# The head stage of a two-layer attention and retention backbone: heads normed in place and rotated later, rope tables spread on the chip, input on the weight queue

### Which function is being tuned?

```python
# two layers: attention, then retention; each followed by a squared-ReLU MLP; one final RMS norm
m = silu(cond) @ w_mod[i] + b_mod[i]            # six shift, scale and gate vectors of a layer
h = rms_norm(x, norm_g[i, 0]) * (1 + scale) + shift
# layer 0, the stage that the change touches:
qkv = h @ w_qkv                                 # 8 query heads, 2 key heads, 2 value heads of 128
q = rms_norm(q, q_norm); k = rms_norm(k, k_norm)
q, k = axial_rope(q), axial_rope(k)             # latent tokens alone
o = softmax(q k^T / sqrt(128)) v                # latent queries read cached and latent keys
x = x + gate * (o @ w_o)

def axial_rope(x):      # rows of 64 tokens: one half of a head turns with the row, one with the column
    ang = stack([rows * freqs, cols * freqs])
    return stack([x1 * cos(ang) - x2 * sin(ang), x2 * cos(ang) + x1 * sin(ang)])
```

### What does the change do?

Sine and cosine tables are no longer loaded whole (0.5 MB each). A table of 64 KB is loaded ahead of the input, and ScalarE and VectorE spread it by broadcast copies into the weight slot that the last modulation group has left. That slot goes back to the weights when the last head is rotated.

The inputs of blocks 1 and 2 are issued by GpSimd, on the queue of the weights: the second block behind the second projection weights, the third behind the third. Before, the sync engine issued them once the first and second projection weights had landed.

Heads are normed into the places of `qT` and `kT` themselves, in place of a ring of four buffers, and rotated there. The table `rope` says at which step a head is rotated: steps 3 to 28, in place of three steps behind its projection.

Squares, scaling and modulation of the first norms of blocks 1 and 2 are shared among ScalarE, VectorE and GpSimd, where ScalarE had the squares and the modulation; their scaled inputs for block 1 get places of their own. Value projections move. Two modulation groups that were filled into the head stage move to attention (eight groups there, from six). The first six score steps use one pair of PSUM banks, and the last heads more banks.

```diff
-    early = [("mod", 0, hb) for hb in (4, 5)]
-    mods = [("mod", 0, hb) for hb in range(6, 12)]
+    mods = [("mod", 0, hb) for hb in range(4, 12)]
...
-    P.stream = front + [("q", b) for b in range(3)] + early + mods + [("wo", 0), ("wo", 1)] + mlp_blocks(0, extras0) \
+    P.stream = front + [("q", b) for b in range(3)] + mods + [("wo", 0), ("wo", 1)] + mlp_blocks(0, extras0) \
...
-    add("tab")
...
+    for n, b in enumerate(front):
         P.ensure(b)
         add("mod", b, P.bank.next())
         P.release(b)
-    add("x2")
+        if n in (1, 2):
+            add("loadx", n)
+    G["tabslot"] = P.free.pop(0)
     add("nmd", 0, tuple(range(8)))
-
-
+    add("tables")
+
+
+
+    rope = {3: 0, 4: 1, 5: 2, 10: 3, 11: 8, 12: 9, 13: 4, 14: 5, 15: 6, 16: 7, 19: 10, 20: 11, 21: 12, 22: 18, 23: 19,
+            24: 13, 25: 14, 26: 15, 27: 16, 28: 17}
+    order = [rope[s] for s in sorted(rope)]
+    G["rope"] = order
     extra = {s: [] for s in range(40)}
-    for i, s in enumerate((6, 7, 8)):
-        extra[s].append(("nsq", 1, ((0, 1, 2), (3, 4, 5), (6, 7))[i]))
-    for i in range(4):
-        extra[13 + i].append(("nsq", 2, (2 * i, 2 * i + 1)))
-    for t, s in ((1, 8), (2, 17)):
-        extra[s].append(("nstat", t))
-        pieces = []
-        for kcs in ((0, 1, 2), (3, 4, 5), (6, 7)):
-            pieces += [("nxr", t, kcs), ("nmd", t, kcs)]
-        extra[s + 1] += pieces if t == 1 else pieces[:4]
-        if t == 2:
-            extra[s + 2] += pieces[4:]
+    extra[5].append(("nsq", 1, tuple(range(8))))
+    extra[7].append(("nstat", 1))
+    for i, s in enumerate((13, 14, 15)):
+        extra[s].append(("nsq", 2, ((0, 1, 2), (3, 4, 5), (6, 7))[i]))
+    extra[16].append(("nstat", 2))
+    for t, ss in ((1, (8, 8, 8)), (2, (17, 17, 18))):
+        for kcs, s in zip(((0, 1, 2), (3, 4, 5), (6, 7)), ss):
+            extra[s] += [("nxr", t, kcs), ("nmd", t, kcs)]
     extra[8].append(("cache",))
-    for i, s in enumerate((9, 10, 11, 12, 14, 15, 16, 18, 20, 21, 22, 23)):
+    for i, s in enumerate((8, 8, 9, 9, 11, 13, 15, 17, 20, 21, 22, 23)):
         extra[s].append(("v", i))
-    for i, s in enumerate((12, 21)):
-        extra[s] += [("drain",), ("spread", early[i])]
     extra[23].append(("rebank",))
     extra[24].append(("release", ("q", 0)))
     extra[28].append(("release", ("q", 1)))
     extra[30].append(("release", ("q", 2)))
+    extra[max(rope) + 1].append(("tabsdone",))
...
-    scores, outs = Ring([0, 2]), Ring([4, 5, 6])
+    scores, outs = Ring([0]), Ring([4, 5, 6])
...
-        if 0 <= s - 4 < 20:
-            add("qk4", s - 4, G["rbank", s - 4])
-        if 0 <= s - 3 < 20:
-            G["rbank", s - 3] = aux.next()
-            add("qk3", s - 3, G["rbank", s - 3])
+        if s - 1 in rope:
+            add("qk4", rope[s - 1], G["rbank", rope[s - 1]])
+        if s in rope:
+            G["rbank", rope[s]] = aux.next()
+            add("qk3", rope[s], G["rbank", rope[s]])
...
-                main.items = [4, 5, 6]
-                aux.items = [7]
-                P.drain()
+                main.items = [4, 2, 3]
+                aux.items = [5, 6, 7]
+            elif e[0] == "tabsdone":
+                P.held[G["tabslot"]] = "tabs"
+                P.release_slot(G["tabslot"])
...
+    scores.items = [0, 2]
     ahead = 6
     count = 0
-    stride = (4 * (len(micro) - ahead) + 3 * ahead) // 8
+    stride = (4 * (len(micro) - ahead) + 3 * ahead) // 9
...
+    tabs = wsl[:, G["tabslot"], :].bitcast(F32)
+    cosT, sinT = tabs[:, 0:1024], tabs[:, 1024:2048]
...
-            dve = t == 0 and kc % 2 == 1
+            dve = kc % 2 == 1 if t == 0 else kc in (1, 4, 6)
         else:
             dve = kc in ((1, 4, 7) if t == 2 else (3,))
         return (NMD if dve else NMA), (l, wn, t, kc)
 
     def sq_ready(l, wn, part, kc):
-        if (l, wn, part) == (0, 0, 0):
-            return (NSQA, NSQD, NSQP, NSQD)[kc % 4], (l, wn, part, kc)
+        if (l, wn) == (0, 0):
+            return ((NSQA, NSQD, NSQP, NSQD)[kc % 4] if part == 0 else (NSQP, NSQD, NSQA, NSQD, NSQP, NSQD, NSQP, NSQA)[kc]), (l, wn, part, kc)
         return NSQA, (l, wn, part, kc)
+
+    def xr_ready(t, kc):
+
+        return (NXP if kc in ((2, 5) if t < 2 else (2, 5, 7)) else NXD), (0, 0, t, kc)
+
+    def xr_place(t, kc):
+        if t == 2:
+            return ntm[kc % 5]
+        return (bf(kc * 2048, 1024) if t == 0 else bf(kc * 3072 + 1024, 1024)).bitcast(F32)
+
+    def head_place(i):
+
+        t, h = i // 10, QK_HEAD(i)
+        return qT[:, h, tsl(t)] if i % 10 < 8 else kT[:, h, 512 + t * 512:512 + (t + 1) * 512]
+
+    rope_at = {i: n for n, i in enumerate(G["rope"])}
...
-                mm(ps[:, bk, :], PTb[:], qn[:, i % 4, :], start=True, stop=True).then_inc(QKT.of(i), 1)
+                mm(ps[:, bk, :], PTb[:], head_place(i), start=True, stop=True).then_inc(QKT.of(i), 1)
...
+            elif kind == "tables":
+                act.wait_ge(TAB, 0)
+                act.wait_ge(PMOD, ("mod", 0, 3))
+                ac(sinT[0:64].rearrange("p (r c) -> p r c", c=64), ropetab[0:64, 64:80].unsqueeze(2).broadcast_to([64, 16, 64]), AF.Copy)
+                ac(sinT[64:128].rearrange("p (r c) -> p r c", c=64), ropetab[64:128, 64:128].unsqueeze(1).broadcast_to([64, 16, 64]), AF.Copy).then_inc(SINT.of(0), 1)
...
+            elif kind == "tables":
+                dve.wait_ge(TAB, 0)
+                dve.wait_ge(PMOD, ("mod", 0, 3))
+                cp(cosT[0:64].rearrange("p (r c) -> p r c", c=64), ropetab[0:64, 0:16].unsqueeze(2).broadcast_to([64, 16, 64]))
+                cp(cosT[64:128].rearrange("p (r c) -> p r c", c=64), ropetab[64:128, 0:64].unsqueeze(1).broadcast_to([64, 16, 64])).then_inc(COST.of(0), 1)
...
-                if t < 2:
-                    if i >= 4:
-                        dve.wait_ge(QKT, i - 4)
-                        dve.wait_ge(QKC, i - 4)
-                    dst = qn[:, i % 4, :]
-                elif gcol == 0:
-                    dst = qT[:, h, tsl(2)]
+                if t < 2 or gcol == 0:
+                    dst = head_place(i)
...
+            elif kind == "loadx":
+                t = a[0]
+                nc.gpsimd.dma_start(out=xT[:, t], in_=d_xT[:, t]).then_inc(XIN[t].of(0), 16)
...
-                tt(t1[i % 3], qn[:, i % 4, :], cosT[:, tsl(t)], ALU.mult).then_inc(QKC.of(i), 1)
+                pool.wait_ge(COST, 0)
+                if n >= 3:
+                    pool.wait_ge(*roped(G["rope"][n - 3]))
+                tt(t1[n % 3], head_place(i), cosT[:, tsl(t)], ALU.mult).then_inc(QKC.of(i), 1)
...
+                dma(out=ropetab[:], in_=d_tab[:, :]).then_inc(TAB.of(0), 16)
...
-            elif kind == "tab":
-                b = ("mod", 0, 3)
-                sp.wait_ge(SLOT[slot[b]], b)
-                dma(out=cosT, in_=d_cosA[:, :]).then_inc(TABC.of(0), 16)
-                dma(out=sinT, in_=d_sinA[:, :]).then_inc(TABS.of(0), 16)
-
-            elif kind == "x2":
-                for t in (1, 2):
-                    b = ("q", t - 1)
-                    sp.wait_ge(SLOT[slot[b]], b)
-                    dma(out=xT[:, t], in_=d_xT[:, t]).then_inc(XIN[t].of(0), 16)
```

More of the change, by code:

```diff
@@ L107, in release, with release_slot @@
         self.prefetch()
+    def release_slot(self, s):
+        self.free.append(s)
+        self.prefetch()
     def pops(self, n):
@@ L173, in make_plan @@
     add("nxr", 0, tuple(range(8)))
-    for b in front:
+    for n, b in enumerate(front):
         P.ensure(b)
@@ L262, in make_plan @@
             P.ensure(QK_BLOCK(s))
-            P.pops(7)
             add("qk0", s, main.next())
@@ L550, in program @@
     d_w1 = din("w1", [2, 8, 128, 4096]); d_w2 = din("w2", [2, 8, 128, 4096])
-    d_cosA = din("cosA", [128, 1024]); d_sinA = din("sinA", [128, 1024]); d_PT = din("PTm", [128, 128])
+    d_tab = din("tab", [128, 128]); d_PT = din("PTm", [128, 128])
     d_rcs = din("rcs", [128, 2048]); d_rconst = din("rconst", [128, 1028])
@@ L589, in program @@
     maskt = nc.alloc_sbuf_tensor("maskt", [128, 4, 384], F32)
+    ropetab = nc.alloc_sbuf_tensor("tab_sb", [128, 128], F32)
     smallt = nc.alloc_sbuf_tensor("smallt", [128, 4, 24], F32)
@@ L607, in program @@
     P24 = bf(41088, 12288)
-    cosT, sinT = f32(49280, 1024), f32(53376, 1024)
+    tabs = wsl[:, G["tabslot"], :].bitcast(F32)
+    cosT, sinT = tabs[:, 0:1024], tabs[:, 1024:2048]
     scr = f32(57472, 2048)
-    qn = bf(65664, 2048).rearrange("p (i n) -> p i n", i=4)
+    qn = bf(65664, 1024).rearrange("p (i n) -> p i n", i=2)
     rq3, t1c = f32(69760, 512), f32(71808, 512)
@@ L614, in program @@
     t1 = [tmr[:, 0, :], tmr[:, 1, :], t1c]
-    t2 = [tmr[:, 2, :], f32(41088 + 4096, 512)]
+    t2 = [tmr[:, 2, :], f32(65664 + 2048, 512)]
     ntm = [scr[:, 0:512], scr[:, 512:1024], maskf[:, 0:512], maskf[:, 512:1024], maskf[:, 1024:1536]]
@@ L650, in sig @@
         return Signal(nc, name, table, step)
```

(91 more changed lines are left out.)

5 lines of the change are left out of this document (removed).

### What does the profiler show before the change?

The page is one execution under the profiler, slowest core; times in us unless marked ns, Lnnn a source line. Parts: engine busy times, 40 slices in busy tenths (PEclk is TensorE's granted clock), DMA queues, the critical chain, the costliest instruction groups (busy, mean ns, idle before and its releaser), DMA issues.

```text
span 1310.8 us, 22042 instructions; the slowest of 8 cores (1306.6 to 1310.8 us)
## 1 busy us (share of the span) xinstructions
PE 1220.1 (93%) x7570; PEld 639.5 (49%) x7570; DVE 730.6 (56%) x1257; ACT 544.7 (42%) x829; POOL 154.2 (12%) x248
## 2 busy tenths in 40 slices
PE   1678899899999999999999999999999999999997
PEld 0234466654444444444456666666444444444445
DVE  3266333346566567655575546464665566655647
ACT  1467888846412211122564545454562211122133
POOL 3145100000000000000003232323000000000000
PEclk8789999999999999999999999999999999999999
DMA  9951733400664335555110413223236232231104
GB/s 176 224 101 33 121 74 66 81 18 14 150 117 78 66 65 94 100 97 97 33 33 16 98 36 79 50 64 74 58 65 111 54 62 52 45 65 33 33 8 186
DMA packets 20700, 99.20 MB, mean 76 GB/s; under 512 B 3184, under 2 KB 6256, under 8 KB 10992
## 3 DMA queue, kind: packets, MB, share of 16 engines
q0 software_dynamic: 11696, 75.01, 32.4%
q1 hardware_dynamic: 8896, 22.77, 5.2%
HBM read 161.24 MB, written 11.53 MB: 132 GB/s over the span
## 4 chain that ended last, share of the span: by engine, by line
PE 83%; DVE 5%; DMA 4%; ACT 4%; issue 3%; POOL 0%; DVEq 0%; ACTq 0%; SPq 0%; POOLq 0%
PE ps L958 26%; PE ps L970 19%; PE ps L938 11%; PE ps L984 6%; PE ps L901 4%; PE ps L878 3%; DMA xT<-xin 3%; PE ps L998 2%; PE ps L1010 2%; DMA wsl<-wqkv 2%; PE ps L829 2%; ACT arena L1103 1%; PE ps L948 1%; DVE arena L1342 1%; DVE xT L1350 1%
## 5 line engine op out<-in xcount | busy, mean ns | idle before, releaser
L1103 ACT ACTIVATE arena<-ps 128x512 f32<-128x512 f32 (+1 forms) x328 | 248.9, 772 | 477.3 <-PE ps L958 433.3
L958 PE MATMUL ps<-hT,wsl 128*128 128x512 bf16 x1536 | 337.7, 379 | 0.0
L1350 DVE SCALAR_TENSOR_TENSOR xT<-ps,modT,xT 128x512 f32<-128x512 f32 (+1 forms) x392 | 284.8, 738 | 94.4 <-PE ps L938 64.1
L970 PE MATMUL ps<-arena,wsl 128*128 128x512 bf16 x1152 | 256.7, 378 | 0.0
L1342 DVE TENSOR_TENSOR arena<-arena 128x512 bf16<-128x512 f32 x192 | 131.9, 691 | 198.8 <-ACT arena L1103 198.8
L958 PEld LDWEIGHTS ps<-hT,wsl 128*128 128x128 bf16 x1536 | 148.4, 98 | 178.3
L970 PEld LDWEIGHTS ps<-arena,wsl 128*128 128x128 bf16 x1152 | 106.5, 97 | 127.0
L938 PE MATMUL ps<-arena,wsl 128*128 128x512 bf16 (+1 forms) x640 | 127.5, 358 | 0.0
L784 PE MATMUL ps<-scT,wsl 128*128 128x2 bf16 x640 | 104.3, 165 | 0.0
L938 PEld LDWEIGHTS ps<-arena,wsl 128*128 128x128 bf16 x640 | 62.4, 98 | 60.5 <-issue 0.5
L984 PE MATMUL ps<-hT,wsl 128*128 128x512 bf16 x384 | 89.2, 379 | 1.3 <-DVE tmr L1342 1.3
(11 more groups left out here) (124 smaller groups left out, 1133.0 us busy)
## 6 DMA issues: line engine op xcount, KB each, us to landing
wsl<-w POOLq DMA_DIRECT2D x32, 1024.0 KB, 8.1
wsl<-w_mod POOLq DMA_DIRECT2D x24, 1024.0 KB, 11.0
wsl<-wr POOLq DMA_DIRECT2D x8, 1024.0 KB, 8.2
xT<-xin SPq DMA_DIRECT2D x3, 2048.0 KB, 19.7
yT<-xT SPq DMA_DIRECT2D x8, 512.0 KB, 3.0
wsl<-wqkv POOLq DMA_DIRECT2D x3, 1024.0 KB, 25.0
ns<-rsr SPq DMA_DIRECT2D x11, 256.0 KB, 5.2
wsl<-wo POOLq DMA_DIRECT2D x2, 1024.0 KB, 8.5
```

The lines of the kernel that those rows point to most:

```text
L958: ins = mm(ps[:, bk, :], w8(("w1", l, g))[:, kc, oc * 128:(oc + 1) * 128], hT[:, kc, tsl(t)], start=kc == 0, stop=kc == 7)
L970: ins = mm(ps[:, bk, :], w4(("w2", l, g))[:, kc, oc * 128:(oc + 1) * 128], h1[:, G["units", l, g, t], kc, :], start=kc == 0, stop=kc == 3)
L1103: return nc.scalar.activation(out=out, in_=in_, func=func, **kw)
L1350: return nc.vector.scalar_tensor_tensor(out=out, in0=in0, scalar=scalar, in1=in1, op0=op0, op1=op1)
```

### How long did it take before?

| | before |
|---|---|
| median of 3 runs | 1311.61 us (1311.53 to 1311.76) |
| profiled execution | 1311.96 us; span of its slowest core 1310.8 us |
| TensorE matmuls | 1220.1 us busy, 93% of the span |
| VectorE | 730.6 us, 56% |
| ScalarE | 544.7 us, 42% |
| GpSimd | 154.2 us, 12% |
| chain that ended last | TensorE 83%, VectorE 5%, DMA 4%, ScalarE 4%, issue 3% |

### Faster or slower?

Slower: a run takes 0.61% more time than it did.

The changed kernel takes 1319.96 us (median of 4 runs) against 1311.68 us before: ratio 1.0061, 95% interval 1.0048 to 1.0075. It is slower by about 8 us, where 18.5 us less were forecast.

The account below looks back on a forecast made before the run. TensorE was taken to pace the head stage from about 46 us, with holes from the second block's input DMA and the third block's norm. 14 + 6 - 1.5 = 18.5 us gave 1293 us, range 1284 to 1304.

Parts of the forecast that it names:

- 14 us for the earlier input: Head stage, second block: head 11 starts at about 75 us instead of 89.94, some 14 us earlier.
- a landing 10 us earlier: Input transfer of the second token block: there at about 58 us instead of 68.
- Its norm, on three engines, then ends while the first block's last heads and four v groups run.: Second block's norm: finished behind TensorE's remaining first-block work, so head 11 starts at about 75 us.
- Another 4 to 8 us: Head 11 to the last score step before attention outputs: 4 to 8 us saved by ScalarE's relief and more auxiliary banks.
- The way to the other side: Start of attention 3 us later through delayed third projection block, later rotations and one score bank pair: 1315 us; slower 0.04.
- The third item it named: Head stage: the input, in line with the weights, delays the third projection block; part of the 1315 us case.
- two modulation groups more in attention: Attention, TensorE nearly full: two groups moved in at some 0.8 us each cost 1 to 2 us.
- 14 us of gain: Term of the sum for the head stage: head 11 starting some 14 us earlier through the earlier input.
- 6 us of gain: Term of the sum for head 11 to the attention outputs, expected at another 4 to 8 us.
- the cost of 1.5 us: Term of the sum for the two modulation groups moved into attention, put at 1 to 2 us.

### Why was the prediction wrong?

**The main cause.** The forecast was 1293 us, 18.5 us less than before; the kernel took 1319.96 us, some 8 us more. The kernel became 0.61% slower mainly because the squares, scalings and modulations of the second and third block's norms were shared among ScalarE, VectorE and GpSimd. VectorE and GpSimd slow each other down, and VectorE's queue, where the work now stands, also holds the copies that free PSUM banks for TensorE. With these shares put back, and nothing else but the squares of one block spread over three steps, the kernel took 1315.18 us for 1319.96; the ratio to the kernel before went from 1.0061 to 1.0015, which is about 6 of the 8 us (the two intervals leave some 2 us either way).

**Slowed engines, of those 6 us.** With GpSimd's pieces given to VectorE, eleven instructions more on a queue already long, the kernel was faster: 1317.01 us, ratio 1.0034, about 3.5 us. A scaling of VectorE takes 0.68 us with GpSimd quiet, and 1.30 to 1.76 us beside it; GpSimd's own scalings took 1.27 to 1.78 us. The gain arose around the third block's norm: the first head of the second block came only 0.4 us earlier, the last one 3.8 us. What is left, about 2.5 us, goes with the return of squares and modulations to ScalarE, which brought that first head 3.1 us forward (87.7 to 84.6 us). That it is the length of VectorE's queue which costs this was not tried apart.

The Trainium skill, "SBUF — State Buffer", section "SBUF: two separate sides", says that VectorE and GpSimd share one pair of SBUF ports, taken for a whole instruction: by a GpSimd operation, or by a VectorE operation in a two-port mode or, against a GpSimd operation that reads SBUF, one with two inputs in SBUF. This case agrees on two of three: the scaling, with two inputs in SBUF, went from 0.68 us to as much as 1.76 us, and VectorE's norm of a head, which reads one of its two tensors from PSUM, stayed at 0.74 us beside GpSimd's squares. The modulation, with one input in SBUF, went from 0.53 us to 1.19 us and more; by that rule it would have to run in a two-port mode, and no run here shows whether it does.

**The step that failed first: 14 us for the earlier input.** The prediction had head 11, the second of the second block, start 14 us earlier. It argued from the 21.91 us that the chain of waits gives to that block's input, and from a landing 10 us earlier. The landing was right: estimated at about 58 us, it came at 57.2. The size was not: in the mean of eight cores head 11 started 1.9 us earlier (86.3 for 88.3), and 3.2 us on the slowest ones. A piece of the chain lasts from the issue of a transfer to its landing, whatever the engines do meanwhile. ScalarE, which needed the input first, had heads to work on and was idle for 2.62 us. With the steps in that order, an earlier landing alone could give it no more. With shares, rotations and banks put back and the input still on the weight queue, head 19, the last of the second block, came 2.8 us earlier than before (122.2 for 125.0, mean of eight cores), attention 2.4 us earlier, and the kernel took 1311.31 us, ratio 0.9991 (0.9981 to 1.0001).

**"Its norm, on three engines, then ends while the first block's last heads and four v groups run."** It did not. Its squares came at 60 us, its sum at 65.45, and its last piece at 79.5 us, 9 us of scaling and modulation in one chain on VectorE; TensorE waited 5.4 us for a copy that stood behind it. The prediction put the price of VectorE and GpSimd at work together at nothing, and gave no reason for it, though in the kernel before one of the second block's scalings had taken 1.65 us beside GpSimd, for 0.68 us alone.

**"Another 4 to 8 us" from ScalarE's relief and more banks at the end.** The prediction took this off the time from head 11 to attention. From the start of head 11 to the first attention output the changed kernel takes 78.8 us, the kernel before 70.0 (means of eight cores): 8.8 us the other way. Put back one after another, the norm shares took this stretch to 75.8 us, the rotations to 73.6 and the banks to 70.8. Behind head 19 it takes 38.5 us, for 33.2; most of these 5.3 us is work that the late rotations moved there, since with the norm shares back the stretch took 41.3 us with late rotations and 36.9 with early ones, and 33.6 with the old banks as well. Putting the old banks back took the median from 1314.33 to 1311.31 us, so the new banks were a cost and not a gain. Whether ScalarE's relief helped is open: with the norms shared the stretch is 2.8 us shorter beside late rotations (38.5 for 41.3), and no shorter beside early ones (36.8 for 36.9).

**The way to the other side was named, with a wrong main cause.** The prediction held that late rotations and one pair of score banks could bring attention 3 us late, 1315 us. The banks cost about that, 3.0 us between the two medians, but score pair and head banks were put back together. The late rotations were no cost: early ones made the changed kernel slower (1326.03 us), and with the norm shares put back they made no difference (ratios 1.0015 late, 1.0010 early). The third item it named, third projection weights delayed by the input ahead of them, did not come about: TensorE waited for projection weights only once, at the first block, 5.7 us for 5.5 before.

**Right in size:** two modulation groups more in attention were put at 1 to 2 us; attention went from 116.5 to 117.9 us, mean of eight cores. The later stages kept what the head stage lost: from the first output projection to the end 1033.7 us before, 1034.0 after. In the forecast's own terms, 14 us of gain became 1.9, 6 us of gain a loss of 8.8, and the cost of 1.5 us came out at 1.4.

The sum by the ratios, in the order in which the parts were put back: norm shares 6.0 us, rotations 0.7 (within the error), banks 2.5, and the rest of the change 1.2 us to the good (its interval reaches zero). That is 8.0 us. In another order the shares of the sum may differ, as the rotations show: early ones cost some 4.5 us beside shared norms and nothing without them.

### What carries over to other kernels?

A transfer in the chain of waits is worth the idle time of the engine that needs it, not the length of its piece (here 2.62 us, not 21.91); look for that idle time in the consumer's timeline before pricing an earlier load. Work that is spread over VectorE and GpSimd has to be priced by rows in which both run, since instructions of VectorE that read two tensors from SBUF were up to 2.6 times as long beside GpSimd. When engines follow one list in order, a piece moved to an engine also delays what that engine frees further down, PSUM banks above all.

### What was not expected of the hardware?

VectorE's 128x512 f32 scaling went from 0.68 us to as much as 1.76 us beside GpSimd, and GpSimd's rotation product from 1.16 to 1.60 us, so both lose. VectorE was done with eight scalings of the second block in 5.1 us of work, and took 5.9 us for six of them with GpSimd's two beside it.
